# A late group of up weights and all down weights, cast to bf16 in DRAM during the first phase and loaded from there

### What does this kernel compute?

```python
def reference(x, p, g_mix, w_in, ..., w_out, g_ffn, w_up, conv_w, conv_b, w_down, ...):
    a = rmsnorm(h, g_mix[i]); z = a @ w_in[i]          # 1024 -> 1792
    attn_o = windowed_gqa(q, k, v, attn_sink[i])       # band of +-128 tokens
    sgu_o = chunked_sgu(zu, zv, ...)                   # 128x128 mixing of positions
    h = h + concat(rmsnorm(attn_o), rmsnorm(sgu_o)) @ w_out[i]
    c = rmsnorm(h, g_ffn[i])
    gate, val = split(c @ w_up[i])                     # 1024 -> 2 x 2816
    gate = dwconv3_centred(gate, conv_w[i], conv_b[i])
    h = h + (gelu(gate) * val) @ w_down[i]             # 2816 -> 1024
    h = h + (p[i] @ w_ple_proj[i]) * sigmoid(rmsnorm(h, g_ple[i]) @ w_ple_gate[i])
    return rmsnorm(h, g_final)
```

### What does the change do?

Two internal DRAM tensors hold bf16 copies of the down weights and of up group 5. In each of the pairs 4 to 14 of the first phase, GpSimd's queue copies two of the 22 slices of the down weights there, DRAM to DRAM and converting; in pairs 4 to 11 also one slice of each half of up group 5. The loads of group 5 and of the down weights then read the bf16 copies, after all 27 copies have landed. The down loads are issued by SyncE. Two small bias loads share a semaphore.

```diff
+CAST_AT = 31
+CASTS = 16 * (NFC // 2 + 16)
...
         for m, j in enumerate(STEADY):
+            if i >= 4 and m == CAST_AT:
+                put("CAST", i - 4)
...
+    wdn16_d = nc.dram_tensor("w_down16", [NFC, 128, D], BF16, kind="Internal").ap()
+    wup16_d = [nc.dram_tensor(f"w_up16{part}", [8, 128, UPG[5][1] * 128], BF16, kind="Internal").ap() for part in range(2)]
...
                     if gi == 5:
                         q.wait_ge(sgs_done, NBLK)
-                    pool.dma_start(up[gi, part], wup_d[gi, part].rearrange("k p n -> p k n")).then_inc(up_in[gi, part], 16)
+                    up_d = wup_d[gi, part]
+                    if gi == 5:
+                        q.wait_ge(w16_cast, CASTS)
+                        up_d = wup16_d[part]
+                    pool.dma_start(up[gi, part], up_d.rearrange("k p n -> p k n")).then_inc(up_in[gi, part], 16)
+                elif name == "CAST":
+                    i = job[1]
+                    pool.dma_start(wdn16_d[2 * i:2 * i + 2], wdn_d[2 * i:2 * i + 2]).then_inc(w16_cast, 16)
+                    if i < 8:
+                        for part in range(2):
+                            pool.dma_start(wup16_d[part][i], wup_d[5, part][i]).then_inc(w16_cast, 16)
...
-                elif name == "LOAD_DN":
-                    c0, c1 = ((0, DNA), (DNA, 14), (14, NFC))[job[1]]
-                    q.wait_ge(*((out_made, NBLK) if job[1] == 2 else (uvz_made, NBLK)))
-                    for b in range(4):
-                        c_ready(q, b)
-                    pool.dma_start(dn_a if job[1] == 0 else dn_b[:, c0 - DNA:c1 - DNA, :], wdn_d[c0:c1].rearrange("k p n -> p k n")).then_inc(dn_in[job[1]], 16)
...
+                elif name == "LOAD_DN":
+                    c0, c1 = ((0, DNA), (DNA, 14), (14, NFC))[job[1]]
+                    q.wait_ge(*((out_made, NBLK) if job[1] == 2 else (uvz_made, NBLK)))
+                    for b in range(4):
+                        c_ready(q, b)
+                    q.wait_ge(w16_cast, CASTS)
+                    sp.dma_start(dn_a if job[1] == 0 else dn_b[:, c0 - DNA:c1 - DNA, :], wdn16_d[c0:c1].rearrange("k p n -> p k n")).then_inc(dn_in[job[1]], 16)
```

More of the change, by code:

```diff
@@ L426, in build_nc @@
         dn_in = [sem(f"dn_in{k}") for k in range(3)]
-        wg_in, wp_in, ident_in, wsT_in, ind_in, gvec_in, dtab_in, sink_in, bsf0_in, bsf1_in, lng_in, lnb_in, convp_in, gfin_in, bslo_in = [
-            sem(n + "_in") for n in "wg wp ident wsT ind gvec dtab sink bsf0 bsf1 lng lnb convp gfin bslo".split()]
+        w16_cast = sem("w16_cast")
+        wg_in, wp_in, ident_in, wsT_in, ind_in, gvec_in, dtab_in, sink_in, bsf_in, lng_in, lnb_in, convp_in, gfin_in, bslo_in = [
+            sem(n + "_in") for n in "wg wp ident wsT ind gvec dtab sink bsf lng lnb convp gfin bslo".split()]
         xt_made, k_made, v_made, rb_made, q_made, sc_made, pv_made, uvz_made, mix_made, t_made, out_made, gate_made, val_made, dn_made, g_made, p3_made = [
@@ L787, in vector_program @@
                     q.wait_ge(consts_set, 4)
-                    q.wait_ge(bsf0_in, 16)
-                    q.wait_ge(bsf1_in, 16)
+                    q.wait_ge(bsf_in, 32)
                     dve.tensor_copy(bs2x[0:16, :], bsf[0:16, :]).then_inc(bias_hi)
@@ L1115, in sync_program @@
                     sp.dma_start(sinkb, sink_d.partition_broadcast(128)).then_inc(sink_in, 16)
-                    sp.dma_start(bsf[0:8, :], bs8_d).then_inc(bsf0_in, 16)
-                    sp.dma_start(bsf[8:16, :], bs8_d).then_inc(bsf1_in, 16)
+                    sp.dma_start(bsf[0:8, :], bs8_d).then_inc(bsf_in, 16)
+                    sp.dma_start(bsf[8:16, :], bs8_d).then_inc(bsf_in, 16)
                     sp.dma_start(lng_bc, lng_d.partition_broadcast(128)).then_inc(lng_in, 16)
```

### What did one profiled run look like?

How to read it: one execution, slowest core, us unless ns; L and a number is a source line. 1 busy time by engine, 2 the same in 40 slices (tenths; PEclk the granted TensorE clock), 3 DMA queues, 4 the chain that set the end, 5 groups by cost and what they waited for, 6 DMA issues and landing times.

```text
span 1551.7 us, 32746 instructions; the slowest of 8 cores (1543.9 to 1551.7 us)
## 1 busy us (share of the span) xinstructions
PE 1475.2 (95%) x10920; PEld 978.6 (63%) x10920; DVE 903.8 (58%) x1740; ACT 712.0 (46%) x1303; POOL 447.9 (29%) x814
## 2 busy tenths in 40 slices
PE   5899999999885999999999999999999999999996
PEld 3545555555464667585766758677685766758572
DVE  3766676776664366474655647456474655647464
ACT  3655766767632235252443526344252533525242
POOL 5445778777631111011111101111010210100101
PEclk9999999999998899999999999999999999999998
DMA  9549989896499703223230322313122230312122
GB/s 193 95 100 176 170 181 177 166 173 146 108 185 173 126 15 100 54 60 75 46 106 15 99 62 59 88 26 106 32 83 62 59 105 15 99 35 52 35 46 68
DMA packets 144661, 146.35 MB, mean 94 GB/s; under 512 B 103376, under 2 KB 117872, under 8 KB 143856
## 3 DMA queue, kind: packets, MB, share of 16 engines
q1 hardware_dynamic: 122496, 106.73, 26.9%
q0 software_dynamic: 22000, 37.54, 16.8%
HBM read 120.43 MB, written 33.55 MB: 99 GB/s over the span
## 4 chain that ended last, share of the span: by engine, by line
PE 63%; POOL 10%; issue 9%; DVE 7%; DMA 5%; ACT 3%; another core or an unknown queue 1%; DVEq 0%; POOLq 0%; SPq 0%; ACTq 0%
PE ps L620 20%; PE ps L611 15%; PE ps L607 14%; PE ps L629 7%; DMA dn<-w_down 3%; PE ps L556 2%; PE ps L590 2%; POOL upv L1049 2%; DMA x<-x 2%; DVE hR L929 1%; POOL sst L954 1%; DVE sg L926 1%; POOL upg L1049 1%; DVE t L899 1%; ACT sg L740 1%
## 5 line engine op out<-in xcount | busy, mean ns | idle before, releaser
L607 PE MATMUL ps<-cT,upg 128*128 128x258 bf16 x2816 | 374.2, 274 | 2.6 <-DVE upv L780 2.6
L611 PE MATMUL ps<-cT,upv 128*128 128x256 bf16 x2816 | 364.7, 272 | 3.1 <-DVE uT L914 3.1
L620 PE MATMUL ps<-dn,uT 128*128 128x512 bf16 x1408 | 313.6, 383 | 16.2 <-DMA dn<-w_down 16.2
L607 PEld LDWEIGHTS ps<-cT,upg 128*128 128x128 bf16 x2816 | 274.9, 98 | 46.2 <-issue 2.8
L718 ACT ACTIVATE t<-ps,convp 128x256 f32<-128x256 f32 x352 | 196.9, 563 | 231.3 <-PE ps L607 222.3
L611 PEld LDWEIGHTS ps<-cT,upv 128*128 128x128 bf16 x2816 | 273.0, 97 | 42.4 <-issue 6.7
L948 POOL TENSOR_SCALAR ss<-ss 128x1 f32<-128x1 f32 (+1 forms) x112 | 22.3, 199 | 938.9 <-ACT sg L744 395.1
L620 PEld LDWEIGHTS ps<-dn,uT 128*128 128x128 bf16 x1408 | 138.7, 99 | 182.8 <-issue 23.0
L899 DVE SCALAR_TENSOR_TENSOR t<-ps,convp,t 128x256 f32<-128x256 f32 x352 | 169.4, 481 | 104.4 <-ACT t L718 103.4
L901 DVE SCALAR_TENSOR_TENSOR t<-ps,convp,t 128x256 f32<-128x256 f32 x352 | 170.2, 483 | 38.0 <-DVE t L899 1.4
L725 ACT ACTIVATE ge<-t 128x256 bf16<-128x256 f32 x352 | 144.7, 411 | 57.6 <-DVE t L901 55.7
(11 more groups left out here) (116 smaller groups left out, 1505.6 us busy)
## 6 DMA issues: line engine op xcount, KB each, us to landing
hmid<-x SPq DMA_DIRECT2D x32, 512.0 KB, 6.7
hA<-hmid SPq DMA_DIRECT2D x32, 512.0 KB, 4.6
hR<-hmid SPq DMA_DIRECT2D x32, 512.0 KB, 5.1
out<-hR SPq DMA_DIRECT2D x32, 512.0 KB, 3.0
x<-x SPq DMA_DIRECT2D x26, 512.0 KB, 7.4
xT<-xT POOLq DMA_DIRECT2D x12, 512.0 KB, 8.7
upg<-w_up POOLq DMA_DIRECT2D x4, 1024.0 KB, 13.3
upv<-w_up POOLq DMA_DIRECT2D x4, 1024.0 KB, 13.1
```

The lines of the kernel that those rows point to most:

```text
L607: mm = pe.matmul(ps(b)[:, 0:PW + 2], up[gi, 0][:, k, o:o + 128], cT[:, k, LH - 1:LH + PW + 1], start=k == 0, stop=k == 7)
L611: mm = pe.matmul(ps(b + 1)[:, 0:PW], up[gi, 1][:, k, o:o + 128], cT[:, k, LH:LH + PW], start=k == 0, stop=k == 7)
L620: mm = pe.matmul(ps(b), uT[:, ci, ts], dn_row(ci)[:, half * 512:half * 512 + 512], start=ci == 0, stop=ci == NFC - 1)
```

### How fast was the old version?

| what | before |
| --- | --- |
| median of 3 runs | 1563.92 us (1560.66 to 1565.8) |
| the profiled execution | 1553.56 us, span of its slowest core 1551.7 us |
| TensorE busy | 1475.2 us, 95% of the span |
| GpSimd busy | 447.9 us, 29% |
| GpSimd's DMA queue (q0) | 37.54 MB, 16.8% of 16 DMA engines |
| SyncE's DMA queue (q1) | 106.73 MB, 26.9% |

### What happened to the run time?

New time over old: 0.9961, so close to no change.

The change makes the kernel 0.39% faster: the ratio to the kernel before is 0.9961, with a 95% interval of 0.9945 to 0.9977, from 16 runs of each, about 6 us. The medians of all runs are 1560.59 and 1565.14 us. The prediction was 1551 us, a gain of 13.

The account below looks back on a forecast made before the run. TensorE, 95% busy, was taken to bound nearly the whole kernel. Gains of 18.8 us of waits and 4 of clock, less 8 for copies and 2 for residual loads, gave about 13 us: 1551 us, range 1539 to 1572.

Parts of the forecast that it names:

- Faster: Whole kernel: a time below the kernel before, chance 0.62, against 0.16 for within 0.3% and 0.22 for slower.
- The gain at the end of the first phase, 18.8 us of waits and 4 us of clock: Around first down projection: waits of 16.2 us for weights and 2.6 us for scaling vanish; steadier clock adds about 4 us.
- The copies take 57 us of all DMA engines, which have room for 26: First phase: 7.34 MB of copies cost 57 us at GpSimd's 7.8 us per MB; the queues leave 26 us of 233.
- The transfers there have slack: First phase: input load lands in 8.8 us, wanted about a pair later, so only about 8 us of overflow reach TensorE.
- the whole overflow of 31 us: First phase becomes bound by DMA and pays all 31 us against 23 us won: 1572 us; chance of slower 0.22.
- 2 us for residual loads behind the down loads: SyncE's queue: residual loads come later behind the down loads; 2 us allowed as a loss.
- SyncE's queue: Down loads: at 3.9 us per MB against GpSimd's 7.8, they shrink from some 45 us to 23, landing in time.

### Why was the prediction wrong on the size of the gain?

The main cause: the copies to DRAM cost almost as much as the loads that read them save. With the copies alone the kernel took 1.12% longer (a ratio of 1.0112, 1.0049 to 1.0175), some 17.5 us; with the bf16 loads alone it took 1.39% less (0.9861, 0.9787 to 0.9935), some 20 us. The measured change, 0.39% faster (0.9961, 0.9945 to 0.9977) or about 6 us where the prediction had 13, is the difference of the two within these intervals. The prediction had put the copies at 8 us.

- **Faster: right.** The direction held, and so did the path that I named: the down weights land before the first down projection, and the clock around it is steadier. On core 1 the down projection waited 12.8 us for its weights before and does not wait after, and the granted clock of TensorE between 465 and 504 us is 1.00 instead of 0.84.
- **The gain at the end of the first phase, 18.8 us of waits and 4 us of clock: about right.** The loads alone won 20 us. I had counted the 2.6 us wait for the scaling of the last up group as gone; it stayed, at 2.7 us.
- **The copies take 57 us of all DMA engines, which have room for 26: too high a price, and the wrong count.** On cores 0 to 3 the copies took 4.5 to 6.7 us per MB where I had taken 7.8, so 33 to 49 us. Core 1 had more room than that, 23.9% of 245 us or 59 us before the change, and lost 16.5 us all the same. Nor does the share of the DMA engines tell the loss: between 155 and 310 us it was 1.00 on core 1 with the whole copies and with a tenth of their bytes alike, but TensorE did 1136 matmuls in the one and 1254 in the other (1265 before).
- **"The transfers there have slack", so only about 8 us reach TensorE: this step failed.** With the copies alone the kernel took 17.5 us longer, not 8: the first up matmul came 14.8 us later in the mean of the cores, and the latest of the eight cores reached it at 458.6 us where it had been 439.1. The slowest core sets the time. With a tenth of the bytes at the same places it came 3.2 us later, so it is mostly the bytes, and not GpSimd's issues or the order in its queue. I had looked at the slack of one transfer, the transposed input, which is wanted a pair later. I had not looked at SyncE's queue, where a residual buffer is stored and then reloaded for a square that stands in ScalarE's order ahead of the exponentials. On core 1 store and load landed in 5.1 and 5.8 us before and in 9.6 and 7.9 us after (medians of 155 to 400 us), and ScalarE waited 14.9 us for the load where it had not waited before. With the copies at another place of the pair this wait fell to 5.2 us on core 1, but TensorE then waited 23.9 us for transposes there, and the kernel was 1.24% slower than before. That this chain of store, load and square carries the cost is read from the traces; no run took it away alone. The loss is also less than the other extreme that I had named, the whole overflow of 31 us.
- **2 us for residual loads behind the down loads: not seen in the change.** ScalarE waited at most 0.5 us for them on cores 0 to 3. The danger is real: with the bf16 loads and no copies ScalarE waited 8.3 us on core 5, and TensorE 10.9 us in place of 2.5; where the down loads were slowed to 31.6 to 61.4 us, the wait was 29.8 us at its longest and stopped TensorE for 34.8 us.
- **SyncE's queue: not what brings the weights in time.** With GpSimd issuing the bf16 down loads they landed in 20 to 30 us on core 1 and no matmul of the down projection waited for them; the ratio to before was 0.9981 (0.9946 to 1.0016), not told apart from the change. The Trainium skill, "DMA: Bandwidth & Descriptors", section "Issuing engines are not separate DMA queues", says that transfers started by ScalarE, SyncE or GpSimd run on the same 16 DMA engines and interleave. The traces agree with it: with the copies in GpSimd's queue SyncE's stores took 9.6 us in place of 5.1.

It stays open whether the DMA engines or the memory behind them are the limit in the first phase. Core 1 moved 286 GB/s between 465 and 504 us, but only 187 in the first phase at the same share of 1.00, where the mix of transfers is another.

### What carries over to other kernels?

Work that is moved ahead of its use still has to be paid where it goes. Here the copies cost 17.5 us in the first phase, and the loads that they feed saved 20 us. The free share of the DMA engines did not tell this price: a core with room for 59 us lost 16.5 us to copies of some 42 us. Look instead, in every queue and not only in the one that gets the new work, for the chain of a store and a reload, or for a transpose, that an engine in front of TensorE waits for, and ask what happens when each of its transfers takes longer; here a store and a reload went from 5.1 and 5.8 us to 9.6 and 7.9. Where the slowest of several cores sets the time, count the worst core's delay, not the mean.

### What was not expected of the hardware?

- Of two neighbouring cores one lags when the copies are there. With the copies alone the first up matmul came at 458.6 and 449.8 us on cores 0 and 1, at 446.5 and 456.4 on 2 and 3, 457.2 and 446.8 on 4 and 5, 447.0 and 456.8 on 6 and 7; before, all eight lay between 435.1 and 439.1. One of each of these pairs is some 10 us behind, and which one changes from run to run: in twelve runs of the change the spans of the two differ by 8.5 to 16.6 us, 12.4 in the median, now one way and now the other. In the runs of the kernel before the median is 4.6 us, with a tenth of the bytes 4.0. The Trainium skill, "HBM Reference", section "Specifications (TRN2)", says that the two cores of a domain share its bandwidth. A lag of one in each pair agrees with it; that these pairs are such domains, and that the sharing is the cause, no run here shows.
- Loads that repeat one slice of DRAM were slow: the 2304 KB down load took 27.7 to 39.0 us so on the eight cores, against 13.8 to 20.2 us in the change, where its slices are distinct.
